# Output-tile drain one step deeper: later turns, adds ahead of scales, separate banks for the last two turns, expert splits moved

### What does this kernel compute?

```python
for i in range(DEPTH):                       # DEPTH = 2
    j = i // N_MIXERS
    if i % N_MIXERS == 0:
        x = x + gla_mixer(rmsnorm(x, gla_norm[j]), ...)      # ends in o @ w_out
    else:
        x = x + sgu_mixer(rmsnorm(x, sgu_norm[j]), ...)      # ends in (u * mixed) @ w_out
    x = x + hier_moe(rmsnorm(x, moe_norm[i]), ...)
return rmsnorm(x, final_norm)

def hier_moe(h, ...):
    p_group = softmax(h @ w_group + b_group); g_w, g_idx = top_k(p_group, 1)
    chosen = (sub-logits h @ w_sub + b_sub of group g_idx)
    s_w, s_idx = top_k(softmax(chosen), 2); s_w = s_w / sum(s_w)
    # each token's rows go through silu(x @ w1[e]) * (x @ w3[e]) @ w2[e], weighted by g_w * s_w
```

### Which lines change?

The turn of tile t-2 now follows the output product of tile t; the last two tiles are turned one after the other, tile 6 in `m.tr[0]` and tile 7 in `m.turned`. VectorE adds tile t ahead of the scale of tile t-1 (in the last step the other way round) and does the attention's gating work behind both. Router products and folds come a step later, and the last router product is made in two parts of 128 columns. The split of the first expert piece moves behind the drain, that of the second (its low part) behind the expert table in the routing. The diff in full:

```diff
@@ -619,6 +619,11 @@
     dve.scalar_tensor_tensor(out, m.x[:, t, :], m.rstd[:, t:t + 1], m.gain[:], ALU.mult, ALU.mult).then_inc(done, 1)
 
 
+def leave_bank(m, t):
+
+    return m.tr[0] if t == TILES - 2 else m.turned
+
+
 def leave_std(act, m, s, layer, products, t):
 
     act.wait_ge(s.y_used, (products - 1) * TILES + t + 1 + 2)
@@ -628,7 +633,7 @@
 def leave_hi(act, m, s, layer, t):
 
     act.wait_ge(s.n_tr, (1 + 2 * layer) * TILES + t + 3)
-    act.activation(m.ht_hi[:, :, t * P:(t + 1) * P], m.turned[:].rearrange("p (c n) -> p c n", c=DC),
+    act.activation(m.ht_hi[:, :, t * P:(t + 1) * P], leave_bank(m, t)[:].rearrange("p (c n) -> p c n", c=DC),
                    ACT.Copy).then_inc(s.n_hi, 1)
 
 
@@ -645,35 +650,42 @@
 
     dve.wait_ge(s.n_hi, (1 + 2 * layer) * TILES + t + 1)
     cols = slice(t * P, (t + 1) * P)
-    dve.tensor_tensor(m.ht_lo[:, :, cols], m.turned[:].rearrange("p (c n) -> p c n", c=DC),
+    dve.tensor_tensor(m.ht_lo[:, :, cols], leave_bank(m, t)[:].rearrange("p (c n) -> p c n", c=DC),
                       m.ht_hi[:, :, cols].bitcast(F32), ALU.subtract).then_inc(s.n_lo, 1)
 
 
-def leave_turn(pe, m, s, layer, t):
+def leave_turn(pe, m, s, layer, t, products):
 
     n = 1 + 2 * layer
     pe.wait_ge(s.h, n * TILES + t + 1)
-    pe.wait_ge(s.n_lo, n * TILES + t + 2)
+    if t < TILES - 2:
+        pe.wait_ge(s.n_lo, n * TILES + t + 2)
+    elif t == TILES - 2:
+        pe.wait_ge(s.y_used, (products - 1) * TILES + t + 1 + 2)
+    else:
+        pe.wait_ge(s.n_lo, n * TILES + TILES)
     rows = m.hr[:, t % H_RING, :].rearrange("p (n c) -> p c n", c=DC)
     for c in range(DC):
-        last = pe.transpose(m.turned[:, c * P:(c + 1) * P], rows[:, c, :], m.ident[:])
+        last = pe.transpose(leave_bank(m, t)[:, c * P:(c + 1) * P], rows[:, c, :], m.ident[:])
     last.then_inc(s.n_tr, 1)
 
 
-def leave_logits(pe, m, s, layer, p):
+def leave_logits(pe, m, s, layer, p, parts=1):
 
     if p == 0:
         pe.wait_ge(s.r_lo, layer + 1)
-    pe.wait_ge(s.n_lo, (1 + 2 * layer) * TILES + 2 * p + 4)
     both = m.router[layer].both
-    out = m.ps[1][:, LT_AT:LT_AT + 2 * P]
-    cols = slice(2 * p * P, (2 * p + 2) * P)
-    for c in range(DC):
-        if c > 0:
-            pe.matmul(out[0:RP, :], both[:, c, 0:RP], m.ht_lo[:, c, cols], start=False, stop=False)
-        last = pe.matmul(out[0:2 * RP, :], both[:, c, :], m.ht_hi[:, c, cols], start=(c == 0), stop=(c == DC - 1))
-        if c == 0:
-            pe.matmul(out[0:RP, :], both[:, c, 0:RP], m.ht_lo[:, c, cols], start=False, stop=False)
+    n = 2 * P // parts
+    for k in range(parts):
+        pe.wait_ge(s.n_lo, (1 + 2 * layer) * TILES + 2 * p + 2 + 2 * (k + 1) // parts)
+        out = m.ps[1][:, LT_AT + k * n:LT_AT + (k + 1) * n]
+        cols = slice(2 * p * P + k * n, 2 * p * P + (k + 1) * n)
+        for c in range(DC):
+            if c > 0:
+                pe.matmul(out[0:RP, :], both[:, c, 0:RP], m.ht_lo[:, c, cols], start=False, stop=False)
+            last = pe.matmul(out[0:2 * RP, :], both[:, c, :], m.ht_hi[:, c, cols], start=(c == 0), stop=(c == DC - 1))
+            if c == 0:
+                pe.matmul(out[0:RP, :], both[:, c, 0:RP], m.ht_lo[:, c, cols], start=False, stop=False)
     last.then_inc(s.r_mm, 1)
 
 
@@ -696,41 +708,50 @@
     act.activation(m.logit_t[0:2 * RP, :], m.ps[1][0:2 * RP, LT_AT:LT_AT + 2 * P], ACT.Copy).then_inc(s.r_copied, 1)
 
 
-def leave_step(pe, m, s, layer, t, groups):
+def leave_step(pe, m, s, layer, t, groups, products):
 
     if t == 0:
         pe.wait_ge(s.pj_act, groups + 2)
-    if t >= 3 and t % 2 == 1:
-        leave_logits(pe, m, s, layer, (t - 3) // 2)
+    if t >= 2:
+        leave_turn(pe, m, s, layer, t - 2, products)
     if t >= 4 and t % 2 == 0:
-        leave_fold(pe, m, s, layer, (t - 4) // 2)
-    if t >= 1:
-        leave_turn(pe, m, s, layer, t - 1)
+        leave_logits(pe, m, s, layer, (t - 4) // 2)
+    if t >= 5 and t % 2 == 1:
+        leave_fold(pe, m, s, layer, (t - 5) // 2)
     if t == TILES - 1:
-        leave_turn(pe, m, s, layer, t)
+        leave_turn(pe, m, s, layer, TILES - 2, products)
+        leave_logits(pe, m, s, layer, 2)
+        leave_turn(pe, m, s, layer, TILES - 1, products)
         leave_fold(pe, m, s, layer, 2)
-        leave_logits(pe, m, s, layer, 3)
+        leave_logits(pe, m, s, layer, 3, 2)
         leave_fold(pe, m, s, layer, 3)
 
 
 def leave_act_step(act, m, s, layer, t, products):
 
+    if t >= 2:
+        leave_hi(act, m, s, layer, t - 2)
     leave_std(act, m, s, layer, products, t)
-    if t >= 3 and t % 2 == 1:
-        leave_copy(act, m, s, layer, (t - 3) // 2)
-    if t >= 1:
-        leave_hi(act, m, s, layer, t - 1)
+    if t >= 4 and t % 2 == 0:
+        leave_copy(act, m, s, layer, (t - 4) // 2)
     if t == TILES - 1:
-        leave_hi(act, m, s, layer, t)
-
-
-def leave_dve_step(dve, m, s, layer, t, n, step):
-
+        leave_hi(act, m, s, layer, TILES - 2)
+        leave_copy(act, m, s, layer, 2)
+        leave_hi(act, m, s, layer, TILES - 1)
+
+
+def leave_dve_step(dve, m, s, layer, t, n, step, between=None):
+
+    if t < TILES - 1:
+        add_rows(dve, m, s, n, t)
     if t >= 1:
         leave_scale(dve, m, s, layer, t - 1, step)
+    if t == TILES - 1:
+        add_rows(dve, m, s, n, t)
+    if between is not None:
+        between()
     if t >= 2:
         leave_lo(dve, m, s, layer, t - 2)
-    add_rows(dve, m, s, n, t)
 
 
 def leave_dve_end(dve, m, s, layer, step):
@@ -738,6 +759,7 @@
     leave_scale(dve, m, s, layer, TILES - 1, step)
     leave_lo(dve, m, s, layer, TILES - 2)
     leave_lo(dve, m, s, layer, TILES - 1)
+    split_lo(dve, m, s.w, 0, MOE_AT[layer])
 
 
 def norm_dve(dve, m, s, n, step, between=None):
@@ -998,7 +1020,7 @@
             if last_head:
                 if t % 2 == 0 and t + 2 < TILES:
                     turn_pair(t + 2)
-                leave_step(pe, m, s, 0, t, GROUPS_AT_V)
+                leave_step(pe, m, s, 0, t, GROUPS_AT_V, HEADS)
 
     with pe.Fori(0, HEADS - 1) as h:
         head(h, False)
@@ -1048,8 +1070,6 @@
             for t in range(TILES):
                 if t % 2 == 0 and t + 2 < TILES:
                     pair_hi(t + 2)
-                if t == 2:
-                    split_hi(act, m, s.w, 4, raw_count(h, 4, 4))
                 leave_act_step(act, m, s, 0, t, HEADS)
         else:
             for t in range(TILES):
@@ -1110,15 +1130,15 @@
             dve.wait_ge(s.rgh, h * TILES + TILES)
             pair_lo(0)
             router_split(dve, m, s, 0, step)
+            def gated_pair(t):
+                gated(t)
+                gated(t + 1)
+
             for t in range(TILES):
-                if t % 2 == 0 and t + 4 < TILES:
-                    gated(t + 4)
-                    gated(t + 5)
-                leave_dve_step(dve, m, s, 0, t, h * TILES + t, step)
+                ahead = t % 2 == 0 and t + 4 < TILES
+                leave_dve_step(dve, m, s, 0, t, h * TILES + t, step, (lambda: gated_pair(t + 4)) if ahead else None)
                 if t % 2 == 0 and t + 2 < TILES:
                     pair_lo(t + 2)
-                if t == 4:
-                    split_lo(dve, m, s.w, 4, h * 4 + GLA_AT + 4)
             leave_dve_end(dve, m, s, 0, step)
             return
         for t in range(TILES + 2):
@@ -1228,7 +1248,7 @@
                 if final and b == 1:
                     if t == 2:
                         pe.wait_ge(s.mix_used, SLICES * 4 + 2)
-                    leave_step(pe, m, s, 1, t, GROUPS_AT_U + SLICES * 4)
+                    leave_step(pe, m, s, 1, t, GROUPS_AT_U + SLICES * 4, HEADS + SLICES)
 
     with pe.Fori(0, SLICES // 2 - 1) as i:
         pair(i, False)
@@ -1256,11 +1276,11 @@
             act.activation(m.ut[:, q % 2, :], m.pj[q % 2], ACT.Gelu).then_inc(s.pj_act, 1)
             act.wait_ge(s.gt, i * 8 + 4 * b + q + 1)
             act.activation(m.gt_hi[:, c, half * BANK:(half + 1) * BANK], m.ut[:, q % 2, :], ACT.Copy).then_inc(s.gt_hi, 1)
-        split_hi(act, m, s.w, SGU_U_AT + 2 * b + 2, raw_count(i, 4, SGU_U_AT + 2 * b + 2))
         if last:
             for t in range(TILES):
                 leave_act_step(act, m, s, 1, t, HEADS + SLICES)
         else:
+            split_hi(act, m, s.w, SGU_U_AT + 2 * b + 2, raw_count(i, 4, SGU_U_AT + 2 * b + 2))
             split_hi(act, m, s.w, SGU_U_AT + 2 * b + 3, raw_count(i, 4, SGU_U_AT + 2 * b + 3),
                      (s.y_full, i * (2 * TILES) + (HEADS + b + 1) * TILES))
 
@@ -1317,8 +1337,6 @@
             router_split(dve, m, s, 1, step)
             for t in range(TILES):
                 leave_dve_step(dve, m, s, 1, t, i * (2 * TILES) + (HEADS + b) * TILES + t, step)
-                if t == 4:
-                    split_lo(dve, m, s.w, SGU_U_AT + 2 * b + 2, i * RAW + SGU_U_AT + 2 * b + 2)
             leave_dve_end(dve, m, s, 1, step)
             return
         for t in range(TILES):
@@ -1386,8 +1404,9 @@
 
 
 def route_act(act, m, s, layer):
```

(5 more changed lines are left out.)

### What does the profiler show before the change?

The page is one execution under the profiler, slowest core; times in us unless marked ns, Lnnn a source line. Parts: engine busy times, 40 slices in busy tenths (PEclk is TensorE's granted clock), DMA queues, the critical chain, the costliest instruction groups (busy, mean ns, idle before and its releaser), DMA issues.

```text
span 2497.6 us, 32929 instructions
## 1 busy us (share of the span) xinstructions
PE 2286.0 (92%) x11960; PEld 1910.0 (76%) x11960; DVE 1619.6 (65%) x1407; ACT 1276.1 (51%) x1268; POOL 506.1 (20%) x427
## 2 busy tenths in 40 slices
PE   6899999977999999996899899999869999999991
PEld 3678787866888888885899788888758878888870
DVE  5242423367888888886632465566568888888885
ACT  4432222246777777785422211111347778777772
POOL 1100000001324332231100222123013323233311
PEclk7899999988999999998899999999979999999995
DMA  4302110137999999998431322121159999999985
GB/s 149 104 18 78 44 34 11 37 125 258 364 370 375 368 374 371 375 373 312 131 132 75 103 72 71 55 81 50 43 203 369 363 377 379 378 369 370 374 309 205
DMA packets 135960, 539.94 MB, mean 216 GB/s; under 512 B 29440, under 2 KB 62208, under 8 KB 85216
## 3 DMA queue, kind: packets, MB, share of 16 engines
q1 hardware_dynamic: 101792, 449.11, 48.7%
q0 software_dynamic: 34112, 90.07, 10.0%
HBM read 516.03 MB, written 56.62 MB: 229 GB/s over the span
## 4 chain that ended last, share of the span: by engine, by line
PE 64%; DMA 14%; DVE 10%; ACT 6%; issue 4%; POOL 0%; POOLq 0%; DVEq 0%; SPq 0%; ACTq 0%
PE ps_pj L461 13%; PE ps_pj L463 13%; PE ps_pj L462 13%; DMA raw<-in_moe_w_dram 11%; PE ps_tr L461 6%; PE ps_tr L463 6%; PE ps_tr L462 6%; ACT w_hi L429 4%; DVE w_lo L435 4%; PE ps_tr L1585 1%; PE ps_aux L1219 1%; PE ps_tr L964 1%; PE ps_aux L957 1%; DVE x_sb L800 1%; DVE x_sb L1897 1%
## 5 line engine op out<-in xcount | busy, mean ns | idle before, releaser
L435 DVE TENSOR_TENSOR w_lo<-raw,w_hi 128x2048 fp32r<-128x2048 f32 x424 | 973.5, 2299 | 272.0 <-ACT w_hi L429 266.7
L429 ACT ACTIVATE w_hi<-raw 128x2048 fp32r<-128x2048 f32 x424 | 812.3, 1916 | 350.2 <-DMA raw<-in_moe_w_dram 167.4
L461 PE MATMUL ps_pj<-w_hi,xt_hi 128*128 128x512 f32 x1024 | 410.9, 401 | 5.0 <-DVE xt_lo L1632 4.7
L463 PE MATMUL ps_pj<-w_hi,xt_lo 128*128 128x512 f32 x1024 | 405.5, 396 | 0.0
L462 PE MATMUL ps_pj<-w_lo,xt_hi 128*128 128x512 f32 x1024 | 404.5, 395 | 0.0
L461 PE MATMUL ps_pj<-w_hi,ht_hi 128*128 128x256 f32 x1024 | 294.5, 288 | 3.6 <-ACT v_out L1244 3.5
L463 PE MATMUL ps_pj<-w_hi,ht_lo 128*128 128x256 f32 x1024 | 289.7, 283 | 0.0
L462 PE MATMUL ps_pj<-w_lo,ht_hi 128*128 128x256 f32 x1024 | 289.6, 283 | 0.0
L461 PEld LDWEIGHTS ps_pj<-w_hi,xt_hi 128*128 128x128 f32 x1024 | 194.5, 190 | 48.8 <-DVE xt_lo L1632 5.5
L463 PEld LDWEIGHTS ps_pj<-w_hi,xt_lo 128*128 128x128 f32 x1024 | 193.2, 189 | 45.3
L462 PEld LDWEIGHTS ps_pj<-w_lo,xt_hi 128*128 128x128 f32 x1024 | 193.8, 189 | 42.8
(11 more groups left out here) (267 smaller groups left out, 3293.1 us busy)
## 6 DMA issues: line engine op xcount, KB each, us to landing
raw<-in_moe_w_dram SPq DMA_DIRECT2D x384, 1024.0 KB
raw<-in_sgu_w_in_dram SPq DMA_DIRECT2D x16, 1024.0 KB
raw<-in_gla_w_in_dram SPq DMA_DIRECT2D x8, 1024.0 KB
h_rows<-raw POOLq DMA_DIRECT2D x16, 512.0 KB, 2.9
half<-y_rows POOLq DMA_DIRECT2D x16, 512.0 KB, 4.6
v_rows<-v_out POOLq DMA_DIRECT2D x8, 1024.0 KB, 4.6
raw<-in_sgu_w_out_dram SPq DMA_DIRECT2D x8, 1024.0 KB
v_s<-v_rows POOLq DMA_DIRECT2D x8, 1024.0 KB, 5.6
```

The lines of the kernel that those rows point to most:

```text
L429: act.activation(m.w_hi[b % ring][:], m.raw[:, b % RAW, :], ACT.Copy).then_inc(st.hi, 1)
L435: dve.tensor_tensor(m.w_lo[b % ring][:], m.raw[:, b % RAW, :], m.w_hi[b % ring][:].bitcast(F32), ALU.subtract).then_inc(st.split, 1)
L461: pe.matmul(out, hi_l, hi_r, start=first, stop=False)
L463: return pe.matmul(out, lo_l, hi_r, start=False, stop=last)
```

### How long did it take before?

| | |
|---|---|
| median of 3 runs | 2512.03 us |
| profiled execution | 2499.37 us, span 2497.6 us |
| mean granted TensorE clock | 0.956 |
| busy PE / VectorE / ScalarE | 2286.0 / 1619.6 / 1276.1 us |
| chain that ended last | PE 64%, DMA 14%, DVE 10%, ACT 6% |
| first drain, second drain | about 498 to 556 us, about 1777 to 1830 us |

### What was predicted before the run?

The prediction took a VectorE-ScalarE relay to bound the old drains and VectorE's work the new ones. Savings of 11 + 7 = 18 us, from 2512.03 us, gave 2494 us, range 2485 to 2505.

### What happened to the run time?

Faster: a run takes 1.3% less time than it did.

The kernel after takes 2477.58 us (median of 4 runs, 2473.31 to 2480.52) against 2510.46 us before (4 runs, 2507.47 to 2514.35). The ratio is 0.9873, 95% interval 0.9853 to 0.9894: 32.9 us, or 1.3%, faster.

The account below looks back on a forecast made before the run.

Parts of the forecast that it names:

- 41 and 40 us: New drains: VectorE's remaining work, about 33 and 31.6 us, plus some 8 us for the start and one unhidden last tile.
- 2 us for TensorE: Both drains: allowance of 2 us a drain in case TensorE's (PE's) work binds instead of VectorE's.
- The relay as the bound of before: Both old drains: bound by add, square (1.16 us), root (0.30), scale (1.28), subtraction (1.13), next add (1.14), not by an engine.
- the ScalarE trip: Drain tiles: square and root (1.16 and 0.30 us) ahead of the next add; claimed hidden in seven of eight tiles.
- The 4.6 us per drain for the splits: Drains: two expert splits, 2.29 us each, leave VectorE, cutting its work from 37.6 to about 33 us in the first.
- TensorE's work and clock: Old drains: PE busy 44.4 us of 58 at granted clock 0.88, and 39.9 of 55; it may bind, 2 us a drain.
- The tail (last router product and routing): Behind each drain: last router product, 3.7 us before its copy, is halved but in narrower pieces; nothing counted.
- Everything behind the drains shifts along: After the drains: the whole 18 us lies on the path, as routing, gather and the experts' weight stream follow.
- the danger that the weight loads behind the drains come later and eat up the gain: Weight stream: later piece 5 load and split beside routing delay it some 8 us a layer; with narrow-product costs, 2516 us.

### Why was the prediction wrong in size and right in direction?

**The main cause.** The kernel is faster because both drains (the last output tiles of the attention and of the gating unit, each added, normed, turned and scored by the router) lost their relay between engines and are now filled by TensorE. Two changes did it together: VectorE adds the new tile ahead of scaling the one before, and TensorE turns and scores tiles one step later. The stretch from the first add of output rows to the last turned tile fell from 54.1 to 39.1 us and from 49.4 to 37.7 us, and the router and routing work behind it by 2.5 us each, 31.8 us in all, for a measured gain of 32.9 us (2510.46 to 2477.58 us). TensorE was busy 40.55 of 54.08 us in the first drain before and is busy 36.55 of 39.09 us after.

**The step that failed.** The prediction took VectorE's work to set the length of the new drains (41 and 40 us with the start and the last tile), allowed 2 us for TensorE in case it should bind, and counted nothing for the router product and routing behind them. In fact TensorE sets the length, at its full clock (granted clock 1.00, busy 36.55 of 39.09 us and 33.15 of 37.67 us): 39.1 and 37.7 us in place of 43 and 42, and the part behind gave 5.1 us. So the drains gave 8.7 us more than forecast and the part behind 5.1 us more, which is all of the 13.8 us by which the sum fell short of the 31.8 us found.

**The relay as the bound of before: right that no engine was full, incomplete in its path.** The prediction said that add, square and root, scale, low part and next add run round VectorE and ScalarE. That takes 5.4 us a tile, and the kernel before took 5.4 to 5.5 us from add to add three times in the first drain, and 6.6 to 7.6 us the four other times. In two of these four the chain passed TensorE: the router product waited for the newest low part, and the turn and the next output product stood behind it. In the other two it passed a weight split. TensorE's waits ahead of three router products were 6.6 us in the first stretch before, and 1.0 us after, where the router product comes a step later. With the later turns and router products kept and VectorE's old order put back, the relay of VectorE and ScalarE ran at 5.4 to 5.9 us a tile in the first drain and the stretches took 46.6 and 45.8 us (2493.23 us in all, 0.9921 of before); with the new order they take 39.1 and 37.7 us. The new order is therefore worth 7.5 and 8.2 us once the turns are later, and the later turns (with the split, bank and router edits that go with them) the 7.5 and 3.6 us before that. How this is shared was not tried. By an estimate from the starts of the adds, of the 7.5 us in the first drain about 4.3 lay in the two tiles whose chain passed TensorE and 2.7 in the two with a split, each counted over 5.4 us.

**Which part hides the ScalarE trip: incomplete.** The prediction named the add ahead of the scale and the later turn side by side, and did not see that the first is harmful without the second. The add ahead of the scale alone makes the kernel 45 us slower (2556.99 us, ratio 1.0189): the turn of tile t-1 then waits behind TensorE's product for the add, the scale and the low part in a row, 9.35 us from add to add in a tile without a router product, and the stretches grow to 77.4 and 78.2 us. TensorE waits for low parts ahead of four turns, 12.6 us in the first stretch, where it was one turn and 2.5 us before; with turns and router products a step later it is 0.6 us. The order pays only with them, so these edits are one change.

**The 4.6 us per drain for the splits: wrong.** The prediction took both weight splits, 2.29 us each, off a VectorE taken to be the bound. VectorE's work came out as forecast in the first drain, 33.2 us against 33, but it did not set the length. In the second it was 29.8 us against 31.6, since the forecast was taken from a window of 55 us and laid against a stretch of 49.4. With the splits put back into the drain and ahead of the routing, the stretches took 40.0 and 37.7 us and the kernel 2472.99 us (0.9838, 0.9812 to 0.9864), no slower than after, with VectorE 2.3 and 2.2 us busier in the stretches. VectorE waits for TensorE's product, 1.71 us ahead of one add, and a split done there pushes the add back by 0.4 us only. By the chain of waits before, a split did cost time in the old relay (6.6 and 6.9 us from add to add, against 5.4); in the new drain it falls into a wait. The second split never lay between the first add and the last low part, and the last router product ran beside it.

**TensorE's work and clock: mis-sized.** The sum was 41 and 40 us of VectorE plus 2 us for TensorE, so 43 and 42 us; measured were 39.1 and 37.7 us. The prediction read TensorE's busy time (44.4 us in its window) at a granted clock of 0.88 and did not ask what fewer waits would do to it. In the stretches before, the clock is 0.90 and 0.91, in those after 1.00. The kernel after with its last router product in one part does the same 220 matmuls in the first stretch as the kernel before, in 35.53 us of busy time against 40.55: 5.0 us, which go with the clock. In the second stretch it is the same 198 in 32.08 us against 34.33. The level of 1.2 GHz shows in the turn of eight transpositions, 1.94 us where it ran behind a wait of 3.09 us, against 1.04 us where TensorE had no gap. The Trainium skill, TensorE: Matmul & The Clock Gate, Part 1, says that "the default state is throttled, and activity releases the throttle". The trace agrees, with 1.00 in the full stretches and 0.76 to 0.80 in those of the kernel with only the add moved.

**The tail (last router product and routing): counted as nothing, was 5 us.** From the last low part to the token table it took 16.55 us before and 14.0 us after, in each drain. Making the last router product in two parts of 128 columns brought 1.9 us of it in the first drain and 0.5 us in the second (15.91 and 14.54 us with one part). The narrow products cost no more per column than the wide ones: they start 0.06 us apart, the 256-column ones 0.12 us. What is left of the 2.5 us, 0.6 and 2.0 us, the one-part kernel has as well. It goes with the clock: before, the same 16 products started 0.21 us apart in both drains, and in the one-part kernel nine of them in the first drain and none in the second. The moved weight split now stands on this path: the routing starts at its end, 0.4 us after the router's result is there (544.98 and 544.56 us).

**Everything behind the drains shifts along: right, as far as the runs can show.** The prediction also named the danger that the weight loads behind the drains come later and eat up the gain; no such cost shows. From the second token table to the end it took 658.6 us after, 660.2 us with the splits at their old places, and 660.8 us with only the add moved, where the splits are also at their old places. The profile of before has 654.3 us there, but that kernel with the add moved does the same work in this part, so 6 us is what executions differ by, and a smaller cost or gain would not be seen.

**The sum as it should have been**: 15.0 + 11.7 for the stretches in place of 11 + 7, and 5.1 for the tail in place of 0, 31.8 us in place of 18. Left open, since neither was tried: how the gain is shared between later turns and later router products, and what the two separate banks of the last tiles bring by themselves. From the last add to the last low part it took 9.1 us before (543.88 to 552.95) and 8.5 us after (533.67 to 542.19) in the first drain, which speaks for little.

### What carries over to other kernels?

Where a loop is bound by a relay of engines, reordering one engine and deepening another's distance belong together: here the order on VectorE alone cost 45 us, TensorE's later turns and router products (with the moved splits and banks) gave 18.5 us without it, and all together 33 us. Follow the chain of waits over two tiles or more before naming the relay, since not every tile takes the same path. Before crediting work taken off an engine, look for what ends that engine's waits in the new schedule; work that fits a wait costs nothing where it is. And when waits leave TensorE, re-price its own work at the full clock; here 220 matmuls went from 40.6 us to 35.5 us.

### What was not expected of the hardware?

The granted clock fell in the middle of a run of 16 matmuls in the first drain of the kernel with one router part (starts 0.12 us, then 0.21 us apart from 538.12 us on), and did not in the second drain of the same kernel, though TensorE had waited 2.00 us ahead of both. So one wait of 2.00 us was followed by 1.4 us more (15.91 against 14.54 us), and the other was not.

Matmuls of fp32r parts with 128 moving columns took half the time of those with 256 (0.06 against 0.12 us from start to start at the same clock), so splitting the last product by columns had no price of its own that shows here.
